# ScalarE's squares and root of an mLSTM head, and the first tile of the next head: their order exchanged

## What was changed

On ScalarE, the wait for the head's values and `rden`, the four squares and the inverse root now stand ahead of the evacuation of slab 6 (`conv_tile`, or `fox_tile` for the last head), which also carries the split of slab 8 of that numbering. Nothing else is changed.

```diff
@@ -1202,10 +1202,6 @@
                 for j in range(2):
                     nc.scalar.activation(so[:, j, :], so[:, j, :], ACT.Sigmoid).then_inc(sem("m_sig"), 1)
                 act.preload_act_table_set("natural_log_exp_and_others")
-                if more:
-                    conv_tile(hd + 1, 0, hd, 6)
-                else:
-                    fox_tile(0, 0, 0, 0)
                 act.wait_ge(sem("m_values"), primed(hd * NB + NB))
                 act.wait_ge(sem("m_rden"), hd + 1)
                 for c in range(NB):
@@ -1214,6 +1210,10 @@
                                          accum_out=hss[:, c:c + 1]).then_inc(sem("m_sq"), 1)
                 act.wait_ge(sem("m_sq"), hd * NB + NB)
                 inverse_root("m", hd, hss[:], hrs[:], DV)
+                if more:
+                    conv_tile(hd + 1, 0, hd, 6)
+                else:
+                    fox_tile(0, 0, 0, 0)
                 if more:
                     conv_tile(hd + 1, 1, hd, 7)
                 else:
```

## The program it belongs to

```python
qk_m = jax.nn.silu(causal_conv(jnp.concatenate([q_m, k_m], axis=-1), conv_w, conv_b))
...
        num = w_inter[..., None] * jnp.einsum('bhtd,bhde->bhte', qt, C) + jnp.einsum('bhts,bhse->bhte', s, vt)
        den = w_inter * jnp.einsum('bhtd,bhd->bht', qt, n) + jnp.sum(s, axis=-1)
        h = num / jnp.maximum(jnp.abs(den), jnp.exp(-m_t))[..., None]
...
y_a = jax.nn.sigmoid(o_m) * rms_norm_2(h_m, mlstm_norm_g).reshape(B, S, MLSTM_V).astype(x.dtype)
```

## The kernel as it stood

| what | value |
|---|---|
| median of 3 runs | 2052.39 us |
| profiled execution, its own time | 2050.78 us |
| span in its profile | 2049.0 us |
| mean granted TensorE clock | 0.999 |
| PE busy | 2002.3 us (98%) |
| DVE busy | 828.0 us (40%) |
| ACT busy | 763.6 us (37%) |
| POOL busy | 742.0 us (36%) |
| chain that ended last | PE 71%, issue 20%, POOL 4%, DVE 2%, ACT 2% |

### One profiled run, no edit

One profiled execution on the slowest core, in us unless ns is written; L12 is line 12 of the kernel. 1 busy time (PEld: TensorE's weight loads), 2 busy tenths in 40 slices (PEclk: granted clock), 3 DMA queues, 4 the chain that ended last, 5 costly groups with the idle time before them and its releaser, 6 DMA issues.

```text
span 2049.0 us, 27439 instructions
## 1 busy us (share of the span) xinstructions
PE 2002.3 (98%) x9460; PEld 1585.2 (77%) x9460; DVE 828.0 (40%) x1264; ACT 763.6 (37%) x1185; POOL 742.0 (36%) x295
## 2 busy tenths in 40 slices
PE   7999999999999999999989999999999999999999
PEld 5777778888888788878867776766788887888887
DVE  5677674332323534342383344444311264222200
ACT  5354343222223322322255555555422343322211
POOL 2221324444442344444423332222344433444443
PEclk9999999999999999999999999999999999999999
DMA  4111235553322555642212121111233322323322
GB/s 151 62 44 51 62 113 200 190 169 97 104 94 89 175 195 186 202 167 93 79 62 73 61 72 52 57 56 52 62 97 97 93 89 86 99 95 97 111 85 96
DMA packets 56643, 210.75 MB, mean 103 GB/s; under 512 B 6288, under 2 KB 7056, under 8 KB 56592
## 3 DMA queue, kind: packets, MB, share of 16 engines
q1 hardware_dynamic: 56592, 210.08, 31.6%
HBM read 207.96 MB, written 2.10 MB: 103 GB/s over the span
## 4 chain that ended last, share of the span: by engine, by line
PE 71%; issue 20%; POOL 4%; DVE 2%; ACT 2%; POOLq 0%; ACTq 0%; DVEq 0%
PE bank L414 62%; POOL wlo L369 4%; PE bank L448 2%; PE bank L759 1%; PE bank L774 1%; PE bank L785 1%; PE bank L694 1%; DVE xl L1389 1%; PE bank L794 1%; DVE sqn L1383 0%; ACT whi L863 0%; DVE wlo L1396 0%; ACT Dm L1213 0%; PE bank L470 0%; PE bank L766 0%
## 5 line engine op out<-in xcount | busy, mean ns | idle before, releaser
L369 POOL TENSOR_TENSOR wlo<-raw,whi 128x1024 fp32r<-128x1024 f32 (+1 forms) x290 | 738.9, 2548 | 1269.2 <-ACT whi L863 1269.2
L414 PE MATMUL bank<-xh,whi 128*128 128x512 f32 x1688 | 680.4, 403 | 19.5 <-DVE xl L1375 13.1
L414 PE MATMUL bank<-xh,wlo 128*128 128x512 f32 x1688 | 659.1, 390 | 0.0
L414 PE MATMUL bank<-xl,whi 128*128 128x512 f32 x1688 | 658.7, 390 | 0.0
L863 ACT ACTIVATE whi<-raw 128x1024 fp32r<-128x1024 f32 (+1 forms) x298 | 330.2, 1108 | 627.4 <-PE bank L414 614.0
L414 PEld LDWEIGHTS bank<-xh,whi 128*128 128x128 f32 x1688 | 317.7, 188 | 96.4 <-issue 21.1
L414 PEld LDWEIGHTS bank<-xl,whi 128*128 128x128 f32 x1688 | 318.2, 188 | 68.7 <-issue 6.7
L414 PEld LDWEIGHTS bank<-xh,wlo 128*128 128x128 f32 x1688 | 317.6, 188 | 68.0
L414 PE MATMUL bank<-acth,whi 128*128 128x512 f32 x528 | 209.0, 396 | 0.8 <-POOL wlo L369 0.8
L414 PE MATMUL bank<-acth,wlo 128*128 128x512 f32 x528 | 208.8, 395 | 0.0
L414 PE MATMUL bank<-actl,whi 128*128 128x512 f32 x528 | 208.8, 395 | 0.0
(11 more groups left out here) (304 smaller groups left out, 1958.9 us busy)
## 6 DMA issues: line engine op xcount, KB each, us to landing
raw<-w_dram SPq DMA_DIRECT2D x250, 512.0 KB, 3.6
adaw<-ada_dram SPq DMA_DIRECT2D x72, 512.0 KB, 4.4
raw<-wd_dram SPq DMA_DIRECT2D x48, 704.0 KB, 4.1
h<-x_dram SPq DMA_DIRECT2D x4, 512.0 KB, 7.2
out_dram<-h SPq DMA_DIRECT2D x8, 256.0 KB, 3.6
rel<-rel_dram SPq DMA_DIRECT2D x1, 513.0 KB, 7.8
crow<-c_dram SPq DMA_DIRECT2D x1, 512.0 KB, 3.5
gates_raw<-gates_dram SPq DMA_DIRECT2D x1, 384.0 KB, 8.3
```

What stands on the lines that cost most here:

```text
L369: nc.gpsimd.tensor_tensor(wlo[:, s, 0:width], raw[:, s, 0:width], whi[:, s, 0:width].bitcast(F32), ALU.subtract).then_inc(sem("w_lo"), 1)
L414: mm = nc.tensor.matmul(proj[b][:], w[:, s, W], v[:, k, :], start=first and j == 0 and a == 0, stop=last and j == len(chunks) - 1 and a == ...
```

## Timing with the edit

Change in run time: -0.49%.

| | before | after |
|---|---|---|
| median | 2052.22 us (5 runs, 2051.28 to 2053.2) | 2042.12 us (5 runs, 2040.72 to 2043.79) |
| ratio to before | | 0.9951, 95% interval 0.994 to 0.9962 |
| span of the profiled execution | 2049.0 us | 2041.4 us |
| mean granted clock of it | 0.999 | 0.998 |

A forecast was written before the change was run, and what follows sets the result against it. TensorE, busy 98% of the span, was taken to bound the kernel. Four waits of 8.9 us in all plus 4 x 0.16 us hidden make 9.5 us, so 2052.4 - 9.5 = 2042.9 us, range 2040.8 to 2046.0.

The forecast's parts named there:

- The wait goes altogether: TensorE's wait in each mLSTM head: scaled output there near 1217, wanted at about 1221.0, some 4 us to spare, wait gone.
- Its worth, 9.5 us: TensorE's four waits for the scaled head output: 8.9 us recorded plus 4 x 0.16 us hidden by overlapping matmuls, 9.5 us.
- The squares are in the chain: Last head, ScalarE: squares start behind tile and weight split at 1219.20, root ends 1221.7, VectorE scales, TensorE resumes at 1223.70.
- Nothing takes it back: Next slab's weights: they hang on the end of the slab before and a split no later, so no step loses the gain.
- strongest way to the other side: Looped heads: squares' inputs come only as slab 6 ends, tile and split up to 2.5 us late, about 2058 us; slower 0.01.
- The sum: Whole kernel: 2052.4 - 9.5 = 2042.9 us, with TensorE's granted clock taken as hardly leaving full speed.

## Looking back

### Why the prediction was right

Before the change TensorE stood still once in each of four mLSTM heads, waiting for the scaled head output that it is to transpose. The stall was as long as it was because ScalarE, though it had stood idle for 5.84 us (last head), waited for the next tile, took it and its weight split first, and the squares and the root after them. With the order exchanged the wait is gone, and that is the main part of the measured gain: 8.9 us of recorded waits, some 9.9 us by the distance from head to head (44.1 to 44.5 us before, 41.7 after), and 10.1 us between the medians, 2052.22 and 2042.12.

- **The wait goes altogether.** Forecast, and so it is: no wait on the scaled output is left. It lies there 3.95 us before it is wanted; the forecast said about 4.
- **Its worth, 9.5 us.** Forecast as 8.9 us recorded and 0.16 us more for each, because matmuls drawn 0.39 us long follow each other every 0.23 us. The direction was right and the size 0.4 us short: three heads measured 2.47, 2.38 and 2.80 us where the sum would be 2.34, 2.34 and 2.73. About 0.06 us of it in each head is in the eight transposes, which are drawn 1.09 us long behind a stall and 1.03 us without. The Trainium skill, Perfetto Trace Analysis, in "Summary: the profiler window per engine type", says that TensorE's reported end is an estimated one; the trace agrees, as its matmuls overlap by 0.16 us on paper, so a gap is better read from start to start.
- **The wait is time, one for one.** With only TensorE's transposes put six matmuls later and the old order kept, each head got 1.36 us shorter, the time of those six matmuls, and the kernel took 2045.04 us beside 2054.3 (5.4 us of these 9.3 are the heads' and 1.5 are from another wait, at the entry of the attention; for 2.4 us no trace shows a place). With the same move in the changed kernel next to nothing was gained (2041.54 us beside 2042.12). So it was not the place of the transposes, nor that ScalarE and VectorE do other things earlier.
- **The squares are in the chain.** Four more squares, 1.05 us of ScalarE a head, made the waits of the old order 4.4 us longer and its time 7.2 us, the rest beside a lower clock behind two of the four waits, some 1.6 and 1.5 us in its trace. In the new order they cost nothing (2041.65 us).
- **Nothing takes it back.** The forecast's strongest way to the other side was that the squares would hold up the next head's first tile and the weight split behind it, 2058 us. In the changed kernel ScalarE stands idle for 2.0 to 2.2 us between the root and that tile, in every head of two traces, and even with the squares doubled 0.93 to 1.13 us are left.
- **What it did not have: the clock.** The sum assumed full speed on both sides. In one of two traces of the kernel before, a stop of 2.19 us was followed by half speed, and that head took 1.63 us more. On the chip where both ran side by side the medians differ by 11.2 us (2053.41 and 2042.24), 1.3 us over the 9.9 of the waits, and seven of twelve executions of the kernel before had a mean clock of 0.997 where three of the changed kernel's four had 0.999. The trace with the drop lasted 3.3 us longer than the other of the same kernel: 1.63 us behind that stop, and 1.65 us that were lost ahead of the first head's scores, where the change has no part. So both kinds of loss occur; how the 1.3 us are made up of them can't be told from mean clocks and stays open.

### What to carry to other kernels

An engine that is lightly used can still set the pace by the order of its queue: look at each stall of the busy engine, follow it back, and see whether an engine in that chain was idle before it took something else first. Moving work ahead is safe when its inputs are ready early by more than it lasts; here 2.5 us of work went into an idle stretch of 4.6 us (from the reciprocal at 1212.5 to the end of slab 6 at 1217.1). Measure repeated stages from start to start: it gives the stall in full, and it keeps a dip of the clock in one stage from being taken for an effect of the change.

### What the runs showed of the hardware

- TensorE's granted clock can fall behind a short stop, and not each time. Waiting for the scaled head output, the engine made eight stops of 2.0 to 2.6 us in two traces of the kernel before, and the clock fell behind one; of four stops of 3.1 to 3.7 us, with doubled squares and the old order, it fell behind two; of four of 0.6 to 1.2 us, with the transposes later and the old order, behind none. In four traces without this stop it stayed at 0.99 or more behind the first head, up to 1240 us. Behind stops of 2.2 us in the same place it was 1.00 in one trace of the kernel before and in the other 0.71, 0.50 and 0.94 in three windows of 2 us, with eight transposes drawn at 1.97 us in place of 1.09 and matmuls 0.42 us apart in place of 0.23. That is the lower of its two levels, 1.2 GHz where 2.4 is full speed. The Trainium skill, TensorE: Matmul & The Clock Gate, "What's actually happening", has the same two levels and says that idleness is what brings the clock down; the traces agree on the levels, and on idleness in so far as the stop of 2.19 us stands right ahead of the drop, but seven stops of like length had none behind them.
- The same happens where the change has no part. In the first head TensorE stops for 2.3 to 2.6 us ahead of the scores and up to 2.2 us ahead of the values, with either order, and five of eight traces have a granted clock of 0.50 over 2 us or more there: the changed kernel's first trace has 0.79 over 8 us and loses 1.69 us, its second has 1.00. The second trace of the kernel before has it too and loses nothing by it, as the scores then drawn at 3.25 us in place of 1.74 end inside a wait. One trace of each kernel would have put the gain at 7.6 us.
- The spread of executions goes with it. With stops of 3.1 to 3.7 us, in the kernel with doubled squares and the old order, the mean clock was 0.993 in two executions and 0.997 in the other two, and the times 2063.59 and 2065.82 us beside 2059.31 and 2059.44 us.
- A square of 128x256 out of PSUM follows the next after about 0.26 us (four in 1.05 us) when plain, and after 0.45 us when it also keeps a sum for each row.
